# An encoder trunk on eight cores: opening loads in long runs on two queues, and attention units in another order

### What is the reference?

```python
def rms_norm(x, g):
    xf = x.astype(jnp.float32)
    y = xf * lax.rsqrt(jnp.mean(xf * xf, axis=-1, keepdims=True) + EPS)
    return (y * g.astype(jnp.float32)).astype(x.dtype)
...
# x: (8, 2048, 1024) float32; 15 heads of 64 in 3 groups of 5 head slots
# group: (window, dilation) = (128, 1), (512, 4), (2048, 16)
def dilated_attention_mixer(h, w_qkv, q_norm, k_norm, w_o):
    qkv = h @ w_qkv
    q, k, v = jnp.split(qkv, 3, axis=-1)
...
    q = rope(rms_norm(q, q_norm), pos)
    k = rope(rms_norm(k, k_norm), pos)
    outs, lses = [], []
    for g in range(N_GROUPS):
        sl = slice(g * HEADS_PER_GROUP, (g + 1) * HEADS_PER_GROUP)
        radius = DIL_WINDOWS[g] // (2 * DIL_RATES[g])
        o_g, lse_g = dilated_window_group(q[:, :, sl], k[:, :, sl], v[:, :, sl], DIL_RATES[g], radius)
...
    # weights proportional to each group's softmax denominator, per position and head slot
    wts = jax.nn.softmax(jnp.stack(lses, axis=0), axis=0)
    o = jnp.concatenate([outs[g] * wts[g][..., None].astype(outs[g].dtype) for g in range(N_GROUPS)], axis=2)
    return o.reshape(Bn, S, ATTN_WIDTH) @ w_o

def reference(x, ...):
    norm_mix = [l0_norm_mix, l1_norm_mix]
    for i in range(DEPTH):                      # two layers
        h = rms_norm(x, norm_mix[i])
        if i % N_MIXERS == 0:
            x = x + dilated_attention_mixer(h, *mixer_params[i])
        else:
            x = x + short_conv_mixer(h, *mixer_params[i])   # gated width-3 convolution
        x = x + sq_relu_mlp(rms_norm(x, norm_mlp[i]), *mlp_params[i])   # d_ff = 4096
    return rms_norm(x, final_norm)
```

### What does the change do?

x arrives in DRAM as four tiles, each [128 partitions, 8 x 512], so that a load of half a tile reads one long run per partition; the weights of queries, keys and values are laid out with one run per partition too. The loads of x and of the rope tables are issued by SyncE (sp), the small vector sm by ScalarE, and the weights stay with GpSimd; weights of later units wait for given x tiles. The first tile is loaded and processed in two halves of 256 columns, each with all 8 chunks. A first logarithm of one column is put on ScalarE before anything else.

The units come in another order: (0, 0), (0, 1), (1, 0), (2, 0), (1, 1), (2, 1). Pair 0 is complete after unit 3 and pair 1 after unit 5. Unit 1 now opens pair 1 while pair 0 is still being summed; its denominators go to a tile in the place of the later outputs of units 4 and 5 (dearly), and a DMA copies them to a tile in the values' place, of which group 0's heads are no longer needed by then. For that the values lie by head, 16 key tiles of 64 columns each. The mask of units 5 to 7 is added by TensorE as before; unit 5 is now (2, 1), of 4 steps, where it was (0, 1), of 8. The scheduler's estimate of DMA changes: queues share a rate of 320 kB per us. seed_x is called for the output projection with an empty list, so nothing is seeded there.

```diff
-UNITS = [(0, 0), (1, 0), (2, 0), (2, 1), (1, 1), (0, 1)]
+UNITS = [(0, 0), (0, 1), (1, 0), (2, 0), (1, 1), (2, 1)]
+DONE = {3: (0, (0, 2, 3)), 5: (1, (1, 4, 5))}
...
-FILL = 'v11 v10 p1 v20 v21 p2 p3 p4 p5 p6 p7'.split()
-AHEAD = [0, 0, 0, 1, 1, 0, 0, 4]
-PRI_P = [-1100, 300, 900, 3300, 4300, 4650, 6300, 6650]
-PRI_R = [-150, 300, 1300, 2300, 3300, 4300, 6300, 6300]
-PRI_V = [0, 800, 1310]
-PRI_F = [5600, 7900]
+FILL = 'p1 p2 v10 v11 p3 v21 v20 p4 p5 p6 p7'.split()
+AHEAD = [0, 0, 0, 0, 1, 0, 1, 1]
+PRI_P = [-1100, 6400, 5900, 3150, 3300, 3900, 4700, 6650]
+PRI_R = [900, 300, 5350, 6950, 2450, 4500, 6300, 6600]
+PRI_V = [0, 1710, 2810]
+PRI_F = {3: 5700, 5: 8900}
...
-BY_ACT = [[(2, 0), (2, 1), (3, 0), (3, 1)], []]
+BY_ACT = [[(2, 0), (2, 1), (3, 0), (3, 1)], [], []]
+FIN_W = 512
+OPEN = (2, 2)
...
-    LAT_PE, LAT_X, DMA_BW = 0.45, 0.2, 225e3
+    LAT_PE, LAT_X, DMA_BW = 0.45, 0.2, 320e3
...
-    xT_d = din("xT", [1024, T])
+    xT_d = din("xT", [4, 128, 4096])
...
-    wqk_d = din("wqk", [7, 1024, 256])
-    wqk7_d = din("wqk7", [1024, 128])
-    wv_d = din("wv", [3, 1024, 320])
+    wqk_d = din("wqk", [7, 128, 2048])
+    wqk7_d = din("wqk7", [128, 1024])
+    wv_d = din("wv", [3, 128, 2560])
...
-        dtots = [B(U_DT, 4096, True), B(U_HT + 12288, 4096, True)]
+        dtots = [B(U_DT, 4096, True), B(U_V, 4096, True), B(U_HT + 12288, 4096, True)]
+        dearly = B(U_OT + 8192, 4096, True)
...
         def load_x_chunk(tt):
             xb = Xin[tt]
+            f = arena[:, xb[0].off:xb[0].off + 8192].bitcast(F32).rearrange("p (c t) -> p c t", c=8)
+            if tt == 0:
+                for hf in range(2):
+                    cols = slice(256 * hf, 256 * hf + 256)
+                    d = DMA("sp", f[:, :, cols], xv[tt][:, :, cols], [], [b.r(256 * hf, 256 * hf + 256) for b in xb],
+                            "xh%d" % hf, 0, 1 << 20)
+                return d
             for hf in range(2):
-                o = arena[:, xb[0].off + hf * 4096:xb[0].off + (hf + 1) * 4096].bitcast(F32)
-                DMA("pool", o.rearrange("p (c t) -> p c t", c=4), xv[:, 4 * hf:4 * hf + 4, tt * 512:(tt + 1) * 512],
-                    [], [xb[c].r() for c in range(4 * hf, 4 * hf + 4)], "xi%d" % (2 * tt + hf), 0, 1 << 20)
+                d = DMA("sp", f[:, 4 * hf:4 * hf + 4, :], xv[tt][:, 4 * hf:4 * hf + 4, :],
+                        [], [xb[c].r() for c in range(4 * hf, 4 * hf + 4)], "xi%d" % (2 * tt + hf), 0, 1 << 20)
+            return d
...
         p.pri = -1000
-        DMA("sp", sm.ap, sm_d, [], [sm.r()], "sm", 0, 128 * NSM * 4)
+        xl = [load_x_chunk(tt) for tt in range(4)]
+        DMA("act", sm.ap, sm_d, [], [sm.r()], "sm", 0, 128 * NSM * 4)
         DMA("pool", cst.ap[:, 0:C_SEL], cst_d[:, 0:C_SEL], [], [cst.r(0, C_SEL)], "cst", 0, 128 * C_SEL * 4)
-        load_x_chunk(0)
         load_wq(0)
         load_wv(0)
-        load_x_chunk(1)
-        load_x_chunk(2)
-        load_x_chunk(3)
-        DMA("pool", cosf.ap, rope_d[0], [], [cosf.r()], "cosf", 0, 1 << 20)
-        DMA("pool", sinf.ap, rope_d[1], [], [sinf.r()], "sinf", 0, 1 << 20)
+        ACT(rst[0].ap[:, 0:1], sm.ap[:, S_EPS:S_EPS + 1], AF.Ln, [sm.r()], [rst[0].r(0, 2)], 1, ps=False)
+        DMA("sp", cosf.ap, rope_d[0], [], [cosf.r()], "cosf", 0, 1 << 20)
+        DMA("sp", sinf.ap, rope_d[1], [], [sinf.r()], "sinf", 0, 1 << 20)
+        load_wv(1, xl[OPEN[0]])
+        load_wq(1, xl[OPEN[1]])
...
-        load_wv(1)
-        load_wq(1)
-        load_wv(2)
-        load_wq(2)
+        load_wv(2, xl[3])
+        load_wq(2, xl[3])
...
-            CP(Vb[g].ap[:, kt * 320:(kt + 1) * 320], PS(b, 0, 320), [PR(b)],
-               [Vb[g].r(kt * 320, (kt + 1) * 320)], 320)
+            CP(Vb[g].ap.rearrange("p (s k d) -> p s k d", s=5, k=16)[:, :, kt, :],
+               PS(b, 0, 320).rearrange("p (s d) -> p s d", s=5), [PR(b)],
+               [Vb[g].r(s * 1024 + kt * 64, s * 1024 + kt * 64 + 64) for s in range(5)], 320)
...
-            norm_tile(0, lambda c, xb=xb: (xb[c].ap, xb[c].r()), tt * 512, 512, 6 + tt % 2, norm_to_hT, True)
+            n = 256 if tt == 0 else 512
+            for h in range(0, 512, n):
+                p.pri = -500
+                norm_tile(0, lambda c, xb=xb, h=h: (xb[c].ap[:, h:h + n], xb[c].r(h, h + n)), tt * 512 + h, n,
+                          6 + (tt + (h + n) // 512 + (n < 512)) % 2, norm_to_hT, True)
             p.pri = -200
-            proj(0, (0, 1), tt, start_ring)
+            proj(0, (0, 1), tt, start_ring, n)
...
-                run(attention(u, g, [(0, 2 * pr, q_, k_), (1, 2 * pr + 1, q_, k_)], u % 3 == 0, dtots[0], [pO]))
-                if u % 3 == 2:
-                    p.pri = PRI_F[u // 3]
-                    for tt in range(4):
-                        finalize([u - 2, u - 1, u], tt * 512, 512, dtots[0])
+                run(attention(u, g, [(0, 2 * pr, q_, k_), (1, 2 * pr + 1, q_, k_)], u < 2, dearly if u == 1 else dtots[pr], [pO]))
+                if u == 1:
+                    DMA("sp", dtots[1].ap, dearly.ap, [dearly.r()], [dtots[1].r()], "dt", 0, 1 << 20)
+                if u in DONE:
+                    p.pri = PRI_F[u]
+                    for lo in range(0, 2048, FIN_W):
+                        finalize(DONE[u][1], lo, FIN_W, dtots[DONE[u][0]])
```

More of the change, by code:

```diff
@@ L139, in schedule, with landed @@
         span, mark, work, full = 8192 / 2400.0, 30.0, 0.0, True
-        qfree = {"sp": 0.0, "pool": 0.0, "act": 0.0}
+        queues = {"sp": [], "pool": [], "act": []}
+        clock = 0.0
         order = []
         n = len(self.ops)
+        def landed(limit):
+            nonlocal clock
+            while True:
+                heads = [q[0] for q in queues.values() if q]
+                if not heads or clock >= limit:
+                    return False
+                on = [h for h in heads if h[0] <= clock]
+                stop = min([h[0] for h in heads if h[0] > clock] + [limit])
+                if not on:
+                    clock = stop
+                    continue
+                rate = self.DMA_BW / len(on)
+                stop = min(stop, clock + min(h[1] for h in on) / rate)
+                for h in on:
+                    h[1] -= (stop - clock) * rate
+                clock = stop
+                hit = False
+                for q in queues.values():
+                    if q and q[0][0] <= clock and q[0][1] < 1.0:
+                        o = q.pop(0)[2]
+                        o.done = clock + 1.2
+                        hit = True
+                        for s in o.succ:
+                            s.ready = max(s.ready, o.done)
+                            s.nwait -= 1
+                            if s.nwait == 0:
+                                release(s)
+                if hit:
+                    return True
         while len(order) < n:
@@ L151, in schedule @@
                     best = (t, e)
+            if landed(best[0] if best else 1e9):
+                continue
             t, e = best
@@ L176, in schedule @@
             if o.chan is not None:
[L177 to L181, removed]
+                queues[e].append([t + o.cost + 1.2, float(o.nbytes), o])
             else:
@@ L185, in schedule @@
             order.append(o)
[L186 to L192, removed]
+            for s in o.succ if o.chan is None else ():
+                if o.eng == "pe":
+                    lat = 0.0 if s.alts[0][0] == "pe" else self.LAT_PE
+                else:
+                    lat = self.LAT_X
                 s.ready = max(s.ready, o.done + lat)
@@ L196, in schedule @@
                     release(s)
+        while landed(1e9):
+            pass
         self.order = order
@@ L465, in load_w @@
         def load_w(buf, dview, kc, cols_, chan, after=None):
-            o = buf.ap[:, 0:kc * cols_].rearrange("p (c f) -> p c f", c=kc)
-            d = DMA("pool", o, dview.rearrange("(c p) f -> p c f", p=128), [], [buf.r(0, kc * cols_)],
+            d = DMA("pool", buf.ap[:, 0:kc * cols_], dview, [], [buf.r(0, kc * cols_)],
                     chan, nfill(chan), 128 * kc * cols_ * 4)
@@ L539, in build_nc, with load_wq @@
         wv_ap = {}
-        def load_wq(u):
+        def load_wq(u, after=None):
             if u < 7:
-                wq_ap[u] = load_w(Wq[u % 3], wqk_d[u], 8, 256, "wq%d" % (u % 3))
+                wq_ap[u] = load_w(Wq[u % 3], wqk_d[u], 8, 256, "wq%d" % (u % 3), after)
             else:
-                wq_ap[u] = load_w(Wq[u % 3], wqk7_d, 8, 128, "wq%d" % (u % 3))
-        def load_wv(g):
-            wv_ap[g] = load_w(Wv[g], wv_d[g], 8, 320, "wv%d" % g)
+                wq_ap[u] = load_w(Wq[u % 3], wqk7_d, 8, 128, "wq%d" % (u % 3), after)
@@ L550, in load_x_chunk, with load_wv @@
+        def load_wv(g, after=None):
+            wv_ap[g] = load_w(Wv[g], wv_d[g], 8, 320, "wv%d" % g, after)
         def load_x_chunk(tt):
             xb = Xin[tt]
+            f = arena[:, xb[0].off:xb[0].off + 8192].bitcast(F32).rearrange("p (c t) -> p c t", c=8)
```

(58 more changed lines are left out.)

14 lines of the change are left out of this document (6 added, 8 removed).

### What did one profiled run look like?

One profiled execution on the slowest core, in us unless ns is written; L12 is line 12 of the kernel. 1 busy time (PEld: TensorE's weight loads), 2 busy tenths in 40 slices (PEclk: granted clock), 3 DMA queues, 4 the chain that ended last, 5 costly groups with the idle time before them and its releaser, 6 DMA issues.

```text
span 1362.4 us, 20529 instructions; the slowest of 8 cores (1358.9 to 1362.4 us)
## 1 busy us (share of the span) xinstructions
PE 1321.4 (97%) x6711; PEld 624.5 (46%) x6711; DVE 1002.2 (74%) x1631; ACT 731.5 (54%) x1223; POOL 106.9 (8%) x159
## 2 busy tenths in 40 slices
PE   4999999999999999999999999999999999999996
PEld 1467444444444444444444444444444444444444
DVE  3645678998877677676578799888687676676677
ACT  2655667873661652733767445543752733734753
POOL 5200000310000000000000000000000000000031
PEclk9899999989999999999999999999999999999998
DMA  9954462770022222223225132360122222223219
GB/s 238 199 98 95 85 141 94 197 182 1 1 47 47 48 40 40 45 47 60 50 78 124 32 63 42 58 165 2 31 47 39 41 45 47 47 47 55 40 46 217
DMA packets 39447, 102.91 MB, mean 76 GB/s; under 512 B 4416, under 2 KB 17072, under 8 KB 36272
## 3 DMA queue, kind: packets, MB, share of 16 engines
q0 software_dynamic: 29984, 69.48, 27.7%
q1 hardware_dynamic: 8816, 31.61, 8.1%
q10 hardware_dynamic: 544, 0.52, 0.1%
HBM read 131.63 MB, written 12.70 MB: 106 GB/s over the span
## 4 chain that ended last, share of the span: by engine, by line
PE 94%; DVE 3%; DMA 2%; issue 1%; ACT 1%; POOL 0%; DVEq 0%; ACTq 0%; SPq 0%; POOLq 0%
PE psum L365 94%; DVE arena L383 1%; DVE arena L386 1%; DMA arena<-xT 1%; DMA outT<-arena 1%; ACT arena L378 0%; DVE arena L395 0%; ACT psum L378 0%; POOL arena L399 0%; DVE arena L516 0%; ACT arena L515 0%; ACT arena L393 0%; DVEq L327 0%; DVEq L258 0%; ACTq L258 0%
## 5 line engine op out<-in xcount | busy, mean ns | idle before, releaser
L365 PE MATMUL psum<-arena 128*128 128x512 bf16 (+6 forms) x6711 | 1321.4, 365 | 29.1 <-ACT arena L515 14.9
L365 PEld LDWEIGHTS psum<-arena 128*128 128x128 bf16 (+2 forms) x6711 | 624.5, 101 | 725.8 <-issue 86.7
L383 DVE TENSOR_TENSOR arena<-arena,psum 128x512 f32<-128x512 f32 (+2 forms) x364 | 245.1, 686 | 77.3 <-PE psum L365 68.8
L1066 DVE TENSOR_TENSOR arena<-arena 128x512 bf16<-128x512 bf16 (+1 forms) x444 | 221.0, 526 | 8.2 <-DMA arena<-win 2.0
L378 ACT ACTIVATE arena<-psum 128x512 bf16<-128x512 f32 (+2 forms) x264 | 172.7, 674 | 71.4 <-PE psum L365 62.3
L383 DVE TENSOR_TENSOR arena<-arena 128x512 f32<-128x512 f32 (+4 forms) x211 | 178.8, 874 | 21.7 <-ACT arena L378 13.0
L383 DVE TENSOR_TENSOR psum<-arena,psum 128x512 f32<-128x512 f32 x144 | 100.1, 695 | 128.0 <-PE psum L365 126.3
L378 ACT ACTIVATE psum<-psum 128x512 f32<-128x512 f32 x144 | 84.1, 585 | 200.0 <-PE psum L365 192.0
L386 DVE SCALAR_TENSOR_TENSOR arena<-arena 128x512 bf16<-128x512 f32 (+3 forms) x202 | 156.7, 813 | 18.4 <-ACT arena L378 14.5
L393 ACT COPY arena<-psum 128x512 f32<-128x512 f32 x170 | 99.5, 588 | 118.9 <-PE psum L365 110.3
L393 ACT CAST arena<-psum 128x512 bf16<-128x512 f32 (+2 forms) x138 | 78.9, 577 | 84.8 <-PE psum L365 84.3
(11 more groups left out here) (30 smaller groups left out, 113.3 us busy)
## 6 DMA issues: line engine op xcount, KB each, us to landing
arena<-xT POOLq DMA_DIRECT2D x16, 1024.0 KB, 12.0
arena<-wup POOLq DMA_DIRECT2D x32, 512.0 KB, 6.2
arena<-wdn POOLq DMA_DIRECT2D x32, 512.0 KB, 6.2
arena<-arena SPq DMA_DIRECT2D x14, 512.0 KB, 6.1
arena<-scr SPq DMA_DIRECT2D x14, 512.0 KB, 6.8
arena<-win POOLq DMA_DIRECT2D x12, 512.0 KB, 6.1
outT<-arena SPq DMA_DIRECT2D x12, 512.0 KB, 5.9
xs<-arena SPq DMA_DIRECT2D x4, 1024.0 KB, 4.2
```

The costliest lines, as they stand in the source:

```text
L365: i = e.matmul(o, lhsT=l, rhs=r, start=s0, stop=s1, skip_group_check=True)
L383: return p.op(eng, lambda e: e.tensor_tensor(out=out, in0=in0, in1=in1, op=op), R, W, cost)
L1066: alts = [(e_, lambda e: e.tensor_tensor(out=out[0], in0=a[0], in1=b[0], op=op), c_dve(n, True) if e_ == "dve" else 0.25 + 0.002 * n) for ...
```

### How fast was the old version?

| what | before |
|---|---|
| time, median of 3 runs | 1362.93 us (lowest 1361.7) |
| the profiled execution: its own time, its span | 1363.98 us, 1362.4 us |
| TensorE (PE) busy | 1321.4 us, 97% |
| VectorE (DVE) busy | 1002.2 us, 74% |
| ScalarE (ACT) busy | 731.5 us, 54% |
| GpSimd (POOL) busy | 106.9 us, 8% |
| the chain that ended last: through PE | 94% |
| DMA: the software queue q0, the hardware queue q1 | 69.48 MB, 31.61 MB |

### Faster or slower?

Run time stayed within half a per cent, down by 0.31%.

| what | before | after |
|---|---|---|
| time, median of 11 runs each | 1363.20 us | 1358.91 us |
| ratio, 95% interval | | 0.9969 (0.996 to 0.9979) |
| median of the eight cores' spans in the profiled execution | 1361.9 us | 1354.6 us |
| slowest core in the profiled execution | 1362.4 us | 1356.1 us |

A forecast was written before the change was run, and what follows sets the result against it. The prediction took TensorE, busy 97%, as the bound, with the opening bound by x and late attention by VectorE. About 11 us plus 5 us off 1363 gave 1347 us, 8 times in 10 between 1337 and 1361.

The forecast's parts named there:

- First matmul at about 8 us, 4.5 earlier: Opening: with x on its own queue and only 1 MB before the first squares, TensorE's 12.4 us first wait shortens by 4.5.
- Half of the other waits gone, 3.5 us: Opening: of TensorE's other 6.8 us of waits for ScalarE's squares and VectorE's normalisation, half goes, 3.5 us.
- Most of the clock loss gone, 3 us: Opening: gaps let TensorE's clock fall to 0.70 and 0.79, costing 1.9 and 2.1 us; 3 us of it comes back.
- Attention gains 5 us, because VectorE's work is spread earlier: From 210 to 300 us, VectorE is the limit; starting with both pairs of group 0 spreads its work earlier, gaining 5 us.
- Four more mask multiplies for VectorE: Attention: the later mask unit changes, so four more mask multiplies fall to VectorE; hence only half the gain, 5 us, is counted.
- The sum of independent terms: Whole kernel: about 11 us from the opening plus 5 us from attention, added to 16 us, giving 1347 us.
- Nothing expected at the end: Last 20 us: the prediction gave no term for this stage; its gains were only in the opening and attention.
- The way to end slower: VectorE's work bunches, doubling the 11 us lost late, and x and weights sharing DMA engines eat the opening's gain: about 1374 us.

### Why was the prediction right or wrong?

The main cause of the measured outcome, 4.3 us faster: the change acts mainly through the instruction lists of TensorE, VectorE and ScalarE, and hardly through the loads. With the new lists kept word for word and the opening loads issued in the old way (the first tile still in two halves), the kernel took 1360.1 us against 1363.9 before, which is 3.7 us of the gain; with the old lists kept and the new loads under them (first tile whole), 1365.4. The 1.2 us between 1360.1 and the changed kernel's 1358.9 lie within the intervals of both. Under the old loads the new lists lowered what TensorE lost to idle time and low clock in the first 60 us from 23.3 to 21.3 us, and raised it in attention from 10.6 to 13.9; they also hold eight mask matmuls fewer, by estimate 1.8 us. The new loads took a further 2.1 us off the first 60 us. Which part of the lists gives the remainder is open.

The forecast was 16 us: 11 from the opening and 5 from attention. The opening gave 4.1, and attention took 3.0. The direction held, and so did the range of 1337 to 1361 us, but by its width, and by gains that I hadn't counted; that is luck. The 1347 us did not hold: the gain was about a quarter of the forecast. Point by point:

- *First matmul at about 8 us, 4.5 earlier.* This is the step that failed first: it came at 12.07 us, before at 12.38, on the slowest cores; the median core's first wait ended 1.2 us earlier (11.1 against 12.3). The first square had only waited for 1 MB before as well, half of the chunks instead of half of the columns, so halving put no fewer bytes ahead of it, and it made the runs 1 KB long: 188 GB/s from 4 to 16 us. With the halves in 8 KB runs the rate was 260, and TensorE started later, at 13.1 us, since the constants and weights in the other queue then came last. I had counted x as the only load in the way.
- *Half of the other waits gone, 3.5 us.* On the slowest core TensorE waited 19.9 us in the first 60 where it had waited 19.7: a wait of 4.4 us for the second half of the tile and 1.9 for a weight took the place of the old ones. On the median core its idle time fell by 1.0 us in all, the first matmul's gain included.
- *Most of the clock loss gone, 3 us.* Right in size: 3.1 us before, none after. But it doesn't need the new loads: with the old loads under the new lists the clock also stayed at 1.00 for the first 60 us. In all eight kernels the loss goes with the halves of the first tile: none in the three with halves in 1 KB runs, 1.5 us with halves in 8 KB runs, 2.2 to 4.3 us with a whole first tile. The halves were not tried with the rest of the lists held.
- *Attention gains 5 us, because VectorE's work is spread earlier.* Attention lost 13.6 us where it had lost 10.6. The work did move earlier, but not out of the late attention, where it was wanted. Three stretches of before, core 3, then of after, core 7 (busy us of PE, PEld, DVE, ACT, POOL):

```profile
60.00:150.00 90.00, 90.00 (x640) 58.23 (x639) 39.60 (x48) 50.57 (x79) 5.96 (x9) 1.00 0.50 95
150.00:210.00 60.00, 59.91 (x390) 27.36 (x387) 47.33 (x53) 42.61 (x59) 1.76 (x2) 1.00 0.51 111
210.00:300.00 90.00, 83.40 (x588) 39.29 (x587) 84.30 (x104) 71.99 (x101) 14.27 (x19) 0.94 0.68 179
```

```profile
60.00:150.00 90.00, 87.89 (x660) 47.65 (x659) 57.33 (x69) 59.51 (x84) 4.24 (x8) 0.98 0.51 114
150.00:210.00 60.00, 60.00 (x412) 37.37 (x410) 33.72 (x43) 32.77 (x53) 3.71 (x7) 1.00 0.44 93
210.00:300.00 90.00, 82.76 (x529) 38.02 (x528) 81.55 (x95) 69.28 (x98) 10.82 (x16) 0.94 0.64 179
```

  VectorE did 57.3 us of work from 60 to 150 where it had done 39.6, but then 33.7 instead of 47.3 up to 210, and the end was nearly as full as before: 81.6 of 90 us, where it had been 84.3.
- *Four more mask multiplies for VectorE.* The other side of this was put at nothing: the same four steps leave TensorE, eight matmuls of 512 columns (5449 of them with a whole first tile, where there had been 5457). At their 219 ns each that is a gain of 1.8 us, by estimate.
- *The sum of independent terms.* The opening's and the order's gains were added as if each stood alone. The new opening with the old order took 1369.0 us, the old opening with the new order 1368.9: each part alone costs 5 us. In both, attention lost 20 to 22 us to TensorE's idle time and clock, against 10.6 before and 13.6 after. That this comes from the lists is shown on the new order: old loads under lists drawn up for the new ones lose 13.9 us there, old loads with lists drawn up for them 19.8 (those lists also lack the halves). Why those lists are that much worse, I can't say from these runs. Each part alone had the FILL, AHEAD and PRI values of one of the two kernels, and both sets had been written for a whole kernel; other values were not tried, so 5 us is the price of a part with these.
- *Nothing expected at the end.* The last 20 us lost 9.0 us where they had lost 12.4. It goes with the two cores of a pair (0 and 1, 2 and 3, and so on) no longer ending together: in one run, cores that ended 0.1 us apart idled 12.9 us there, cores 2.7 us apart 9.4. But the profile of before overstates it: three of its four pairs ended within 1 us, and in 34 runs of before 42 of 136 did, against 2 of 44 after. Such pairs ended 2.3 us later than others, so the end is worth, by estimate, some 0.6 us. The link was read from traces and spans and not tried.
- *The way to end slower* was bunched VectorE work and an opening whose loads share the engines. Signs of both showed: attention lost 3.0 us more, and the first constants landed 9.3 us after issue where they had taken 3.7. They kept the gain small without turning it.

### What carries over to other kernels?

Where every engine runs a list fixed ahead, a change of inputs to the list maker is a new program: before crediting a part, run it with the lists held and the loads exchanged, and the other way round. A gain in a wait counts only if the next load that the same instruction needs is there as well; list all of them, with their bytes and queues. Where work moves from one engine to another, count it on both. And compare cores over all runs, not in one profile each: by two profiles the median core gained 7.3 us, by 34 and 11 runs 4.7, and the time of the slowest core kept 4.3.

### What did the runs show of the hardware?

Cores of a pair (0 and 1, 2 and 3, and so on) that end together have slower stores. Output stores landed in 6.2 and 5.9 us (median of the 512 KB ones) on cores 0 and 2 of the run with the old lists and the new loads, whose partners ended within 0.3 us, and in 3.5 and 3.8 us on cores 4 and 6, whose partners ended 2.4 to 2.7 us apart. That the one core slows the other is the likely reading, and no run tried it. The Trainium skill, HBM Reference, Specifications (TRN2), says that the two NeuronCores of a domain share its bandwidth and that each gets about 358 GB/s when both stream. The sharing would fit these stores; the level was not reached, since core 1's DMA engines were 98% busy at 234 GB/s over its last 20 us.

A small load in one queue is held up by large loads in another, and longer runs there hold it up more. The constants, 64 KB on GpSimd's queue, landed 7.7 to 9.3 us after issue on the eight cores beside x in 1 KB runs on SyncE's queue, 9.7 to 12.7 beside x in 8 KB runs, and 3.1 to 4.2 with the loads in one queue and the constants first. On the slowest core of the run with the first tile's halves in 8 KB runs (KB each, us to landing):

```profile
arena<-cst POOLq DMA_DIRECT2D x1, 64.0 KB, 11.4
```

The Trainium skill, DMA: Bandwidth & Descriptors, Queues, rings and completion order, says that each DMA engine takes turns between the queues that it has work for, a whole packet at a time. The constants' delay fits that, but no run here shows the turns.
